# A hybrid retention, attention and mixture-of-experts block: modulation in four column quarters, expert bias and last turn in other places

### Which function is being tuned?

```python
mod = jax.nn.silu(c) @ w_ada[i] + b_ada[i]          # (1, 6 * 1024)
sh1, sc1, g1, sh2, sc2, g2 = jnp.split(mod[:, None, :], 6, axis=-1)
h = modulate(x, norm1[i], sh1, sc1)                  # rms_norm(x, norm1) * (1 + sc1) + sh1, in full: modulate(x, norm1[i], sh1, sc1)
hc = modulate(ctx, norm1[i], sh1c, sc1c)
qr, kr, vr, gr, qa, ka, va, gate_r, gate_a = split_in_proj(h @ w_in[i])
...
x = x + g1 * merge_branches(o_r, gr, o_a, gate_r, gate_a, w_ret_o[i], w_attn_o[i], w_out[i])
...
def expert(acc, xs):
    w1e, b1e, w2e, b2e, ce = xs
    a = t @ w1e + b1e
    gate = jnp.minimum(a[:, :EXPERT_FF], SWIGLU_LIMIT)
    up = jnp.clip(a[:, EXPERT_FF:], -SWIGLU_LIMIT, SWIGLU_LIMIT)
    out = (gate * jax.nn.sigmoid(SWIGLU_ALPHA * gate) * (up + 1)) @ w2e + b2e
    return acc + ce[:, None].astype(out.dtype) * out, None
```

### What was edited?

The 2048 columns of w_ada are fetched and multiplied in four quarters of the features, two units each, every unit in four transfers with runs of 1 KB (before: two transfers, 2 KB). The order of the first twelve units is new, as are their buffers and where the splits of the first four projection units stand. The open tiles are continued after each of the first three quarters and ended after the fourth. The experts' output bias enters the sums with one column of each bank in the round of expert 1 and with the other 511 in the rounds of experts 29 and 30. In the round of expert 31 its turn stands ahead of the first output block.

```diff

 def units():

-    out = [("scale", 0, 0), ("scale", 0, 1), ("scale", 0, 2), ("half", 0), ("scale", 0, 3), ("half", 2)]
-    out += [("scale", 1, k) for k in range(3)] + [("half", 1), ("scale", 1, 3), ("half", 3)]
+    out = [("scale", 0, 0), ("scale", 0, 1), ("half", 0), ("half", 2), ("scale", 1, 0), ("scale", 1, 1)]
+    out += [("half", 1), ("half", 3)] + [("scale", q, k) for q in (2, 3) for k in range(2)]
     gates = [(g, k) for g in range(2) for k in range(KB)]
     behind = {("vr", 2): 2, ("gr", 2): 1, ("vr", 3): 2, ("gr", 3): 1, ("gate_r", 0): 1, ("gate_r", 1): 1,
               ("gate_a", 0): 1, ("gate_a", 1): 1, ("ret_o", 0): 1, ("ret_o", 1): 1, ("ret_o", 2): 1, ("ret_o", 3): 1,
...
 UNITS = units()
 NPRE = len(UNITS)
 UNIT_AT = {u: n for n, u in enumerate(UNITS)}
-RING_START, RING = (0, 1, 2, 3, 4, 5, 6, 7, 0, 2, 1, 4), (6, 7, 0, 1, 3, 2, 5, 4)
+RING_START, RING = (0, 1, 2, 6, 4, 5, 3, 7, 0, 1, 4, 5), (0, 1, 4, 5, 2, 3, 6, 7)
 UNIT_SLOT = [RING_START[n] if n < 12 else RING[(n - 12) % 8] for n in range(NPRE)]
 UNIT_USE = [UNIT_SLOT[:n].count(s) for n, s in enumerate(UNIT_SLOT)]
-TRANSFERS = [2 if u[0] == "scale" else 1 for u in UNITS]
+TRANSFERS = [4 if u[0] == "scale" else 1 for u in UNITS]
 UNIT_COUNT = [16 * sum(TRANSFERS[m] for m in range(n + 1) if UNIT_SLOT[m] == s) for n, s in enumerate(UNIT_SLOT)]
 LAST_UNIT = {s: n for n, s in enumerate(UNIT_SLOT)}
 SPLIT_NO = [0, 2, 1, 3] + list(range(4, 2 * len(CHUNKS)))
...

     plan = [(("xT", j), "act" if j % 2 else "dve") for j in range(4)] + [(("scale", 0), "act"), (("cols", 0), "dve")]
-    plan += [(("cT", j), "act" if j % 2 else "dve") for j in range(4)] + [(("scale", 1), "act"), (("cols", 1), "dve")]
+    plan += [(("cT", j), "act" if j % 2 else "dve") for j in range(4)]
+    for q in range(1, 4):
+        plan += [(("scale", q), "act"), (("cols", q), "dve")]
     reader = {"qr": "dve", "kr": "dve", "vr": "act", "gr": "dve", "qa": "act", "ka": "act",
               "gate_r": "act", "gate_a": "act"}

...

             unit = UNITS[n]
             if unit[0] == "scale":
-                _, h, k = unit
-                return (scale_used, 3 * h + k + 1) if k < 3 else (psum_full, TILE_AT[("scale", h)] + 1)
+                _, q, k = unit
+                return (psum_full, TILE_AT[("scale", q)] + 1) if k else (scale_used, q + 1)
             if unit[0] == "gates":
                 return gates_summed, KB * unit[1] + unit[2] + 1
             return chunk_released(unit[1] // 2)
...
                 if unit[0] == "half":
                     dst, src = raw[s][:], half_source(unit[1])
                 elif unit[0] == "scale":
-                    _, h, k = unit
-                    dst = raw[s][:].rearrange("p (k c) n -> p k c n", c=2)
-                    for kp in range(2):
-                        src = w_ada[0, (2 * k + kp) * P:(2 * k + kp + 1) * P, 0:2 * D] \
-                            .rearrange("p (c b n) -> p c b n", c=2, b=2)[:, :, h, :]
-                        sp.dma_start(dst[:, kp], src).then_inc(raw_in[s], 16)
+                    _, q, k = unit
+                    dst = raw[s][:].rearrange("p a (c n) -> p a c n", c=2)
+                    for kk in range(4):
+                        src = w_ada[0, (4 * k + kk) * P:(4 * k + kk + 1) * P, 0:2 * D] \
+                            .rearrange("p (c b n) -> p c b n", c=2, b=4)[:, :, q, :]
+                        sp.dma_start(dst[:, kk], src).then_inc(raw_in[s], 16)
                     return
                 else:
                     dst = raw[s][:].rearrange("p a b -> p (a b)")
...
             sp.dma_start(rows[:, 2:4, :], x[0].rearrange("(t p) d -> p t d", p=P)).then_inc(in_rows, 16)
             sp.dma_start(ident[:], consts[:, C_ID:C_ID + P]).then_inc(in_ident, 16)
             sp.dma_start(sel[:], consts[:, C_SEL:C_SEL + 8]).then_inc(in_ident, 16)
-            for n in range(6):
+            for n in range(4):
                 load(n)
             sp.dma_start(rows[:, 0:2, :], ctx_in[0].rearrange("(t p) d -> p t d", p=P)).then_inc(in_context, 16)
-            for n in range(6, 11):
+            for n in range(4, 10):
                 load(n)
             sp.dma_start(rope_a[:], consts[:, C_ROPEA:C_ROPEA + 512]
                          .rearrange("p (a t f) -> p a t f", a=2, t=2)).then_inc(in_rope_a, 16)
             sp.dma_start(gains[:, 0, :], q_norm[0:1, :].broadcast_to([P, AD])).then_inc(in_rope_a, 16)
             sp.dma_start(gains[:, 1, :], k_norm[0:1, :].broadcast_to([P, AD])).then_inc(in_rope_a, 16)
-            load(11)
+            for n in range(10, 12):
+                load(n)
             sp.dma_start(rope_r[:], consts[:, C_ROPER:C_ROPER + 1024]
                          .rearrange("p (a t f) -> p a t f", a=2, t=2)).then_inc(in_tables, 16)
             sp.dma_start(dist[:], consts[:, C_DIST:C_DIST + 512]
...
             def high_rows(h):

                 was_read(act, ("cols", h))
-                for k in range(4 * h, 4 * h + 4):
+                for k in range(2 * h, 2 * h + 2):
                     act.activation(hH[:, k, CTX:], xT[:, k, CTX:], ACT.Identity, scale=scale1[:, k, 0:1],
                                    bias=shift1[:, k, 0:1]).then_inc(h_rounded, 1)

...
                     done(act.activation(xT[:, 2 * j:2 * j + 2, at_:at_ + 256],
                                         bank_of(name)[:].rearrange("p (a b) -> p a b", b=256), ACT.Copy))
                 elif kind == "scale":
-                    split_high(name[1])
                     full(act, name)
-                    done(act.activation(mod1[:, name[1], :], bank_of(name)[:], ACT.Copy))
+                    done(act.activation(mod1[:, name[1], :], bank_of(name)[:, 0:2 * P], ACT.Copy))
                 elif kind == "ada":
                     j = name[1]
                     full(act, name)
                     done(act.activation(mods[j // 4][:, (j % 4) * CW:(j % 4 + 1) * CW], bank_of(name)[:], ACT.Copy))
                 elif name == ("cols", 0):
                     high_rows(0)
+                    split_high(0)
                     split_high(2)
                     act.wait_ge(in_context, 16)
                     for t in range(2):
                         act.activation(xT[:, 4 * t:4 * t + 4, 0:CTX], rows[:, t, :].rearrange("p (a b) -> p a b", b=CTX),
                                        ACT.Square, accum_out=stat[:, 4 + t:5 + t]).then_inc(squares, 1)
                     std(4, 2)
-                elif name == ("cols", 1):
-                    high_rows(1)
-                    split_high(3)
+                elif kind == "cols":
+                    high_rows(name[1])
+                    if name[1] == 1:
+                        split_high(1)
+                        split_high(3)
                 elif kind == "proj":
                     _, w, c_, t = name
                     if w in ("qa", "ka"):
...
                     dve.tensor_tensor(hL[:, k, CTX:], modulated[:, k % 2, :], hH[:, k, CTX:].bitcast(f32), ALU.subtract) \
                         .then_inc(h_split, 1)

-                for k in range(4 * h, 4 * h + 4):
+                for k in range(2 * h, 2 * h + 2):
                     if k >= 2:
                         dve.wait_ge(h_split, k - 1)
                     dve.tensor_scalar(modulated[:, k % 2, :], xT[:, k, CTX:], scale1[:, k, 0:1], shift1[:, k, 0:1],
                                       ALU.mult, ALU.add).then_inc(h_full, 1)
-                    if k % 4:
+                    if k % 2:
                         rest(k - 1)
-                rest(4 * h + 3)
+                rest(2 * h + 1)

             def norm_rows(col, t0):

...
                 elif kind == "cols":

                     h = name[1]
-                    ks = slice(4 * h, 4 * h + 4)
-                    split_low(h)
+                    ks = slice(2 * h, 2 * h + 2)
                     full(dve, name)
-                    m = bank_of(name)[:, 0:16].rearrange("p (k c s) -> p k c s", c=2, s=2)
+                    m = bank_of(name)[:, 0:8].rearrange("p (k c s) -> p k c s", c=2, s=2)

                     def both(i):
-                        return cols_in[:, i, ks].unsqueeze(2).broadcast_to([P, 4, 2])
+                        return cols_in[:, i, ks].unsqueeze(2).broadcast_to([P, 2, 2])

                     sc = scale1[:, ks, :]
                     st.link(dve.tensor_tensor(sc, m[:, :, 1, :], both(BIAS1 // KB + 1), ALU.add))
...
                     was_read(dve, name)
                     was_read(dve, ("xT", 2))
                     was_read(dve, ("xT", 3))
+                    low_rows(h)
                     if h == 0:
-                        low_rows(0)
+                        split_low(0)
                         split_low(2)
                         dve.wait_ge(squares, 4)
                         norm_rows(4, 0)
-                    else:
-                        low_rows(1)
+                    elif h == 1:
+                        split_low(1)
                         split_low(3)
```

(87 more changed lines are left out.)

### What did one profiled run look like?

One profiled execution on the slowest core, in us unless ns is written; L12 is line 12 of the kernel. 1 busy time (PEld: TensorE's weight loads), 2 busy tenths in 40 slices (PEclk: granted clock), 3 DMA queues, 4 the chain that ended last, 5 costly groups with the idle time before them and its releaser, 6 DMA issues.

```text
span 1458.7 us, 16587 instructions
## 1 busy us (share of the span) xinstructions
PE 1377.7 (94%) x6322; PEld 727.8 (50%) x6322; DVE 512.6 (35%) x978; ACT 326.3 (22%) x535; POOL 64.3 (4%) x43
## 2 busy tenths in 40 slices
PE   5899999999999999999999999989899898999997
PEld 3588677878788863334343433333343342333332
DVE  3655545545577732222213112221221222112212
ACT  4644755424444321001010101001010010100000
POOL 0140033003000000000000000000000000000000
PEclk9999999999999999999999999999999999999999
DMA  9813311234678899999999999999999999999996
GB/s 359 310 58 115 116 58 67 108 140 162 215 272 298 348 383 378 390 428 429 428 428 428 428 430 428 429 427 429 430 428 429 428 428 430 428 429 429 426 427 285
DMA packets 67037, 491.75 MB, mean 337 GB/s; under 512 B 6000, under 2 KB 6640, under 8 KB 40080
## 3 DMA queue, kind: packets, MB, share of 16 engines
q1 hardware_dynamic: 66992, 491.14, 82.1%
HBM read 490.07 MB, written 1.05 MB: 337 GB/s over the span
## 4 chain that ended last, share of the span: by engine, by line
PE 67%; DMA 28%; DVE 2%; ACT 1%; issue 1%; SPq 1%; DVEq 0%; ACTq 0%
PE bank L1797 18%; DMA wx<-in_w_exp_in 16%; DMA wx<-in_w_exp_out 11%; PE bank L1815 9%; PE bank L1491 8%; PE bank L1493 8%; PE bank L1492 8%; PE bank L1774 3%; PE bank L1844 3%; PE bank L1668 2%; PE bank L1573 2%; PE bank L1826 2%; PE bank L1644 1%; PE bank L1656 1%; PE bank L1631 1%
## 5 line engine op out<-in xcount | busy, mean ns | idle before, releaser
L1797 PE MATMUL bank<-wx,xg 128*64 128x512 f32 x2048 | 464.4, 597 | 29.1 <-DMA wx<-in_w_exp_in 27.0
L1797 PEld LDWEIGHTS bank<-wx,xg 128*64 128x64 f32 x2048 | 141.2, 137 | 314.1 <-issue 289.8
L1815 PE MATMUL bank<-wx,act_t 128*64 128x512 f32 x992 | 230.4, 599 | 17.0 <-DMA wx<-in_w_exp_out 16.9
L1491 PE MATMUL bank<-wh,hH 128*128 128x512 f32 x416 | 173.0, 416 | 5.0 <-DVE hL L1033 4.1
L1493 PE MATMUL bank<-wh,hL 128*128 128x512 f32 x416 | 163.9, 394 | 0.0
L1492 PE MATMUL bank<-wl,hH 128*128 128x512 f32 x416 | 163.8, 394 | 0.0
L923 ACT ACTIVATE a_sb<-bank 128x512 f32<-128x512 f32 x32 | 19.1, 597 | 610.4 <-PE bank L1797 610.4
L1815 PEld LDWEIGHTS bank<-wx,act_t 128*64 128x64 f32 x992 | 68.0, 136 | 142.3 <-issue 139.0
L955 DVE TENSOR_TENSOR wl<-raw,wh 128x2048 fp32r<-128x2048 f32 x54 | 123.1, 2314 | 39.0 <-ACT wh L683 39.0
L1409 DVE COPY a_sb<-bank 128x512 f32<-128x512 f32 x32 | 22.1, 692 | 251.0 <-PE bank L1797 251.0
L683 ACT ACTIVATE wh<-raw 128x2048 fp32r<-128x2048 f32 x54 | 100.6, 1907 | 38.3 <-PE bank L1493 32.0
(11 more groups left out here) (239 smaller groups left out, 1162.7 us busy)
## 6 DMA issues: line engine op xcount, KB each, us to landing
wx<-in_w_exp_in SPq DMA_DIRECT2D x128, 2048.0 KB, 37.1
wx<-in_w_exp_out SPq DMA_DIRECT2D x62, 2048.0 KB, 37.2
raw<-in_w_in SPq DMA_DIRECT2D x38, 1024.0 KB, 7.8
raw<-in_w_ada SPq DMA_DIRECT2D x16, 1024.0 KB, 5.0
raw<-in_w_ada SPq DMA_DIRECT2D x16, 512.0 KB, 12.0
raw<-in_w_ret_o SPq DMA_DIRECT2D x8, 1024.0 KB, 8.4
raw<-in_w_attn_o SPq DMA_DIRECT2D x4, 1024.0 KB, 8.9
raw<-in_w_out SPq DMA_DIRECT2D x4, 1024.0 KB, 7.7
```

Of the source, the lines that this page charges most:

```text
L1491: pe.matmul(ps[:], hi, wh[wslot][:, kk, :], start=start, stop=False)
L1797: last = pe.matmul(banks[4 + c][half * HALF:(half + 1) * HALF, :], xg[:, k, place_in_trio(u), :], wx[slot_of(m)][:, at_:at_ + CW], start=k ...
L1815: last = pe.matmul(banks[6][half * HALF:(half + 1) * HALF, :], acts[:, 4 * c + s, :], wx[slot_of(m)][:, s * D + half * CW:s * D + (half + ...
```

### How fast was the old version?

| | |
|---|---|
| median of three runs | 1462.74 us |
| the profiled execution's own time | 1460.53 us |
| its span | 1458.7 us |
| TensorE busy | 1377.7 us (94%) |
| VectorE busy | 512.6 us (35%) |
| ScalarE busy | 326.3 us (22%) |
| chain that ended last | PE 67%, DMA 28%, DVE 2% |
| read from HBM | 490.07 MB |

### Did it help?

Change in run time: +0.82%.

The change makes the kernel slower: 1474.35 us (median of six runs, 1472.04 to 1475.48) against 1462.40 us for the kernel before on the same chip (six runs, 1460.39 to 1462.89). The ratio is 1.0082, 95% interval 1.0071 to 1.0093, or 11.95 us. The forecast was 1454 us. The profiled execution's span is 1471.8 us, 13.1 us over that of before.

What follows compares the result with a forecast made beforehand. TensorE was taken to bound the time from 75 us to the experts, the full weight stream from 600 us on. Opening 5.5, bias 2.5 and end 0.5 sum to 8.5 us off 1462.7: predicted 1454 us, range 1447.5 to 1460.5.

Steps and rivals of the forecast that it cites:

- TensorE's time ahead of the experts goes through to the end: Before the experts: transfers wait for slots TensorE frees, so TensorE time gained there starts the stream earlier and arrives in full.
- later slot release near the end is harmless: Rounds of experts 29 and 30: returning bias products fit TensorE's slack of about 2 us per round; the DMA wait is mostly queue.
- The split that stands ahead of the last modulation comes earlier: Opening: the 2.29 us VectorE split, queued ahead of the modulation while TensorE idles from 45 to 51.09 us, would come earlier.
- 24 products are left instead of 48: 5.5 us: Opening, behind the last modulation: quarters leave 24 open-tile matmuls instead of 48, at 0.23 us each, 5.5 us less.
- Runs of 1 KB cost 3 us: Opening, modulation weights: shorter runs lower the rate to about 330 GB/s, so 8 MB land 3 us later.
- The bias taken out of the round of expert 1: 2.5 us: Round of expert 1: four bias products shrink to one column, freeing about 3.4 us of TensorE; counted as 2.5 us gained.
- The last turn (the transposes of the last expert's first products) ahead of the output product: 0.5 us: End of the kernel: the earlier turn lets VectorE's chain overlap, 0.5 us gained net of any lag from the bias.
- The other side of the forecast: Last quarter lands 6 us or more late, cold-clock quarters eat the opening, 4.2 us late bias exceeds slack: 1466 us; slower 0.05.

### Why was the prediction wrong?

**The main cause.** The kernel after takes 1474.35 us where the one before takes 1462.40 us because the modulation in four quarters puts more serial work ahead of the first finished projection tile, and that tile starts the chain on ScalarE and VectorE that all later work follows. It was read 12.85 us later (68.76 against 55.91 us), and the new opening alone cost 14.9 us (1477.12 against 1462.21 us). An open product is one of the matmuls of the four projection tiles that are begun while the modulation is still incomplete. Before the change, TensorE did 48 of them ahead of the last part of the modulation; after it, 72, in three groups, each followed by the next quarter's weight products, a copy, the short products that turn the result into columns (the selector) and the modulation in series (the first also by the transposes of the context), with nothing else placed on TensorE in between. Between the first open product (25.78 us) and the fourth quarter's (65.82 us) lie 40.0 us: 22.65 us of open products and 17.39 us of such gaps. Before, the stretch up to the last modulation's first product (25.05 to 51.09 us) was 26.0 us: 14.18 us of open products and 11.86 us of the rest. So of the 14.7 us by which that product is later, 8.5 us are the 24 added products (5.5 us at the full clock, 3.0 us because more of them ran at the slow one), 5.5 us the longer gaps and 0.7 us the later start. Two runs show the cause. With the next quarter's weight products and selector placed between the open tiles the kernel took 1462.87 us, 11.5 us less. With the third group moved behind the last modulation it took 1463.92 us, 10.4 us less. Neither removed a product.

Point by point:

- *TensorE's time ahead of the experts goes through to the end; later slot release near the end is harmless.* Right. With the new opening alone the first expert product began 14.9 us later and the span was 15.2 us longer, and with the bias products moved near the end, and the last turn, the old opening ran faster (1458.31 against 1462.21 us), not slower.
- *The split that stands ahead of the last modulation comes earlier.* It did, and gained nothing. The split of 2.29 us ran at 47.02 us before and at 42.78 us after, behind the second quarter's modulation. But the last modulation then waited for TensorE (VectorE's timeline of the kernel after):

```profile
42.78 4.60 DVE L961 TENSOR_TENSOR wl<-raw,wh 128x2048 fp32r<-128x2048 f32 x2 [0.49 <-ACT wh L687]
...
63.95 0.16 DVE L1121 TENSOR_TENSOR scale<-bank,cols_in 128x4 f32<-128x4 f32 x1 [9.99 <-PE bank L1606]
```

  The stretch of idle TensorE that this step was to use was also smaller than the prediction read it: from 45 to 51.09 us TensorE still ran weight products and the selector, and was idle for 4.2 us. Another split went the wrong way, which can be read in the diff: that of the first projection unit was put behind the first modulation on both engines, while the first open product needs it. The first quarter's columns were ready 3.25 us earlier than before (19.92 against 23.17 us), and yet the first open product ran 0.73 us later (TensorE's timeline, before and after):

```profile
25.05 0.77 PE L1491 MATMUL bank<-wh,hH 128*128 128x512 f32 x1 [1.91 <-DVE hL L1033]
```
```profile
25.78 0.79 PE L1497 MATMUL bank<-wh,hH 128*128 128x512 f32 x1 [5.90 <-DVE wl L961]
```

  Putting that split back in front gave 5.1 us (1469.24 us), part of it by the clock.
- *24 products are left instead of 48: 5.5 us.* This is the step that failed and decided the outcome. It counted the work behind the last modulation and let only the split and the weights' arrival move that modulation's start; the 24 products more that TensorE had to do ahead of it, and the gaps between their groups, stood in the sum at nothing. They moved it by 14.7 us, and the opening that was counted as 5.5 us gained cost 14.9 us when it was run alone. The fourth quarter's weights were there by 49 us (330 GB/s from 47 to 48 us, 6 GB/s from 49 to 50 us), and their products stood in TensorE's order behind 24 others until 60.9 us. Nor were the products left the right thing to count. Only one tile's share has to be done before the next chain starts: 12 products before (51.09 to 55.91 us, 4.8 us), 6 after (65.82 to 68.76 us, 2.9 us), so the gain was 1.9 us against a start that was 14.7 us later. The other tiles' products hide behind VectorE's work on the finished ones: the transposes of the rotated heads follow with the same 12.5 to 12.9 us of delay although TensorE had half as many products left.
- *Runs of 1 KB cost 3 us.* Too much. With runs of 1 KB in the old opening, and nothing else changed, the kernel took 1462.93 instead of 1462.21 us: 0.7 us, and at most 2.5 us by its interval. The rate of the transfers fell by 3 to 6% in two windows, and the chain of waits of the kernel before has no transfer in it from 20.3 to 80 us. The Trainium skill, in "DMA: Bandwidth & Descriptors", section Specifications, puts the smallest transfer for line rate at 512 B. The traces agree only roughly: both run lengths are above that, and the rate still fell.
- *The bias taken out of the round of expert 1: 2.5 us.* The mechanism was right, and the size nearly. With bias and last turn changed alone the kernel took 1458.31 instead of 1462.21 us, 3.9 us; on top of the new opening they gave 2.8 us (1474.35 against 1477.12). The bias was not run without the last turn. In the trace with these two alone TensorE reached the end of that round's input products 3.7 us sooner (17.04 us from its first to its output products, 20.72 before), while it was the full engine and the stream was not.
- *The last turn (the transposes of the last expert's first products) ahead of the output product: 0.5 us.* No sign of it. In both kernels TensorE stands idle for 0.84 us between the output product of expert 30 and that of the last expert. VectorE's chain is now done at 1448.4 us, but the product has to wait until VectorE has read expert 30's sum out of the same bank (1452.51 + 0.69 us, product at 1453.30; before, 1439.48 + 0.69 and 1440.27). The last turn was not run by itself.
- *The other side of the forecast* named late transfers, the slow clock and the bias at the end, and gave 1466 us. Only the clock had a part in the loss. At 0.23 us a product the 72 products would take 16.6 us; they took 22.65 us. Before, 48 took 14.18 us where 11.0 us would do. Each group of open products of the kernel after ran in part at 0.43 us a product, at the lower of TensorE's two levels, 1.2 GHz: the first, second and fourth from their start (0.50 from 65.80 to 68.80 us, behind 1.90 us without work), the third from its sixth product on. Where the gaps were filled it was 2.4 GHz (1.00 from 30.80 to 58.80 us). A gap of this length does not always bring the slow clock: with the first split put back in front, the third group stayed at full clock behind the same 1.90 us. The Trainium skill, "TensorE: Matmul & The Clock Gate", section "HAM oscillation — how this bites in real kernels", describes groups of products that each start slow, with waits for transfers between them. This case's traces agree in part: three of the four groups started slow and one did not, and the waits were for other engines.

What stays open: against the kernel with only bias and last turn changed (1458.31 us), the new opening still took 4.6 us more with the gaps filled (1462.87) and 5.6 us more with the third group late (1463.92). Both still have the 5.90 us wait for the first split; putting that in front was not tried together with either. And the fourth quarter's weights were issued from 37.31 us on in the kernel after, once the second quarter's products had freed their buffers, where the kernel before had issued its last ones by 28.6 us. How much each of these, and the new order of units, has to do with the rest was not isolated.

### What carries over to other kernels?

Cutting a stage finer so that work can start earlier pays only if the pieces' own chains run beside the work. Write down the engine's program order and walk through it with the durations, and put the next piece's small products between the big ones, not behind them. Ask which single output the next engines wait for, and count the products ahead of that one; what is left over on the engine afterwards may cost nothing. When there are idle gaps, even of 2 us, allow for the products behind them to run at the slow clock: here most groups did.

### What did the runs show that had not been expected?

- Filling gaps of a few us was worth more than their length. Interleaving took 9.96 us off the first read (58.80 against 68.76 us), since the products also ran at the full clock. TensorE's idle time between the first open product and the fourth quarter's fell from 8.0 to 2.3 us, 5.7 us; some 4 us are the clock's.
- Two traces of the same opening differ: the first expert product is at 533.40 us before and at 535.15 us with only the ending changed. The first read is at 68.76 us in the kernel after and at 67.05 us in the run with the same opening and the old ending. A difference of under 2 us at either point says nothing from one trace; counted from there to the end of the span, kernels with the old ending take 925.3, 925.6 and 926.1 us, and those with the new one 921.6 to 923.8 us.
